# A depthwise convolution moved from VectorE to TensorE, with its LayerNorm spread over a loop and plain f32 decays

## The edit

The convolution becomes matrix products in plain f32. `u` of one tile of 128 channels is written to DRAM and read back as `u4`: 128 partitions are four time shifts of 32 channels, for each of four parts of the tile. For each part 8 products (`GROUPS`) of 32 output channels and 256 tokens sum the taps 4 at a time, with diagonal weight blocks `cw` prepared on the host; the 4 parts of a tile go to 4 groups of 32 output partitions. Tiles 0 and 1 are done between the `v` blocks of the own-token stage, tiles 2 and 3 in the loop's steps 2 and 3. ScalarE evacuates with the bias. The LayerNorm's steps move into the loop (steps 5 to 13), its last part stays behind it. The decays are summed from the unsplit `e_la` in plain f32; `la_hi` and `la_lo` go away.

```diff
+GROUPS, PARTS = 8, 4
+SHIFTS = 4
+STEP = P // SHIFTS
+CONV_AFTER = {"v0": 0, "v2": 1}
+CONV_TILE = {1: 2, 2: 3}
+CONV_NORM = {5: -1, 8: 0, 10: 1, 13: 2}
+ROWS_OUT = {14: 0, 16: 1, 18: 2, 20: 3}
+ROWS_BACK = {15: 0, 17: 1, 23: 2, 25: 3}
...
+            def rows_away(j):
+
+                proj_v.wait(sp, f"cv{j}")
+                zero_p.wait(sp, "u")
+                sp.dma_start(d_u[j], u[:, j]).then_inc(rows_out, 16)
+
+            def rows_again(j):
+
+                b = j // 2
+                if j == 0:
+                    wk_v.wait(sp, f"lo{KD - 1}")
+                    cb_p.wait(sp, "cb")
+                elif j == 2:
+                    gl_p.wait(sp, f"lev{L[-1]}")
+                else:
+                    conv_p.wait(sp, f"c{j - 1}")
+                sp.dma_start(cw[b][:].rearrange("p a m -> p (a m)"), d_cw[j]).then_inc(rows_back[b], 16)
+                sp.wait_ge(rows_out, 16 * (j + 1))
+                for s in range(SHIFTS):
+                    sp.dma_start(u4[b][s * STEP:(s + 1) * STEP], d_u[j].rearrange("(q c) t -> c q t", q=PARTS)[:, :, s:s + TH - 2]
+                                 ).then_inc(rows_back[b], 16)
...
             for n in range(RAW, len(STREAM)):
                 stream(STREAM[n])
+                if n in ROWS_OUT:
+                    rows_away(ROWS_OUT[n])
+                if n in ROWS_BACK:
+                    rows_again(ROWS_BACK[n])
                 if STREAM[n] in WV_AFTER:
                     gl_p.wait(sp, f"lev{L[-1]}")
+                    if STREAM[n] != WV_AFTER[0]:
+                        conv_p.wait(sp, f"c{CT - 1}")
...
-                    pool.tensor_tensor(la_lo[:, j % 2], e_la[:, j % 2], la_hi[:, j % 2].bitcast(F32), ALU.subtract).then_inc(ep_gl, 1)
...
+            def conv_out(j):
+
+                b = bank[6 if j < 2 else 3]
+                conv_p.wait(act, f"c{j}")
+                conv_a.done(act.activation(conv[:, j], b[:, j % 2 * OWN:(j % 2 + 1) * OWN], ACT.Identity, bias=vec("conv_b", j)), f"c{j}")
...
-                    act.activation(la_hi[:, j % 2], e_la[:, j % 2], ACT.Copy).then_inc(e_gh, 1)
...
-            def convolve(first, count):
-
-                for n in range(first, min(first + count, TAPS * CT)):
-                    k, j = divmod(n, CT)
-                    tap = vec("taps", k * CT + j)
-                    if k == 0:
-                        proj_v.wait(dve, f"cv{j}")
-                        ins = dve.tensor_scalar(conv[:, j], u[:, j, 0:OWN], tap, vec("conv_b", j), ALU.mult, ALU.add)
-                    else:
-                        conv_v.wait(dve, f"{j}t{k - 1}")
-                        ins = dve.scalar_tensor_tensor(conv[:, j], u[:, j, k:k + OWN], tap, conv[:, j], ALU.mult, ALU.add)
-                    conv_v.done(ins, f"{j}t{k}")
...
+                if i in CONV_NORM:
+                    conv_norm(CONV_NORM[i])
...
                 if l == 0:
-                    gain_v.wait(pe, "gain1")
+                    conv_a.wait(pe, "c1")
...
+            def convolve(j):
+
+                b, buf = bank[6 if j < 2 else 3], j // 2
+                pe.wait_ge(rows_back[buf], 16 * (SHIFTS + 1) * (j % 2 + 1))
+                if j == 0:
+                    gain_v.wait(pe, "gain1")
+                elif j == 2:
+                    proj_a.wait(pe, f"cg{CT - 1}")
+                else:
+                    conv_a.wait(pe, f"c{j - 1}")
+                for g in range(GROUPS):
+                    for q in range(PARTS):
+                        ins = pe.matmul(b[q * STEP:(q + 1) * STEP, j % 2 * OWN:(j % 2 + 1) * OWN], cw[buf][:, q * GROUPS + g],
+                                        u4[buf][:, q, SHIFTS * g:SHIFTS * g + OWN], start=g == 0, stop=g == GROUPS - 1,
+                                        skip_group_check=True)
+                conv_p.done(ins, f"c{j}")
...
-                terms = [(upto_r, i - 1)] * (i > 0) + [(later_r, i)]
+                terms = [(upto_c, i - 1)] * (i > 0) + [(later_c, i)]
                 for n, (mask, j) in enumerate(terms):
-                    pe.matmul(bank[2][:, 0:DK], mask[:], la_hi[:, j % 2], start=i == 0, stop=False, skip_group_check=True)
-                    ins = pe.matmul(bank[2][:, 0:DK], mask[:], la_lo[:, j % 2], start=False, stop=n == len(terms) - 1, skip_group_check=True)
+                    ins = pe.matmul(bank[2][:, 0:DK], mask[:], e_la[:, j % 2], start=i == n == 0, stop=n == len(terms) - 1,
+                                    skip_group_check=True)
...
+                if i in CONV_TILE:
+                    convolve(CONV_TILE[i])
...
+    cw = np.zeros((CT, SHIFTS, STEP, PARTS, GROUPS, STEP), np.float32)
+    taps = np.asarray(conv_w[0]).reshape(TAPS, CT, PARTS, STEP)
+    for k in range(TAPS):
+        for m in range(STEP):
+            cw[:, k % SHIFTS, m, :, k // SHIFTS, m] = taps[k, :, :, m]
```

More of the change, by code:

```diff
@@ L109 @@
 VECS = [("c", KD), ("sh1", KD), ("sc1", KD), ("sh2", KD), ("sc2", KD), ("g_mix", KD), ("g_ffn", KD), ("conv_b", CT),
-        ("ln_g", CT), ("ln_b", CT), ("gla_g", 1), ("taps", TAPS * CT)]
+        ("ln_g", CT), ("ln_b", CT), ("gla_g", 1)]
 COL, NCOL = {}, 0
@@ L158, in build_program @@
     d_wfo = dram("wfo", [FT, P, W])
+    d_cw = dram("cw", [CT, P, W])
+    d_u = dram("u_rows", [CT, P, TH + 1], kind="Internal")
     d_out = dram("y", [OWN, D], kind="ExternalOutput")
@@ L201, in build_program @@
         ones = r.put("ones", [P])
-        later_r = r.put("later_r", [P], F32R)
-        upto_r = r.put("upto_r", [P], F32R)
+        later_c = r.put("later_c", [P])
+        upto_c = r.put("upto_c", [P])
         a2 = r.put("a2_sb", [DK])
@@ L244, in build_program @@
         ones_r = r_xo.put("ones_r", [P], F32R)
-        e_ka = r_wka.put("e_ka", [2, KA])
+        u4 = [r_wka.put("u4a", [PARTS, TH - 2])]
+        cw = [r_wka.put("cwa", [PARTS * GROUPS, STEP])]
+        e_ka = r_wka.restart().put("e_ka", [2, KA])
         e_dec = r_wka.put("e_dec", [2, DK])
@@ L267, in build_program @@
         sh_bc = r_lq.restart().put("sh_bc", [KD, P])
+        u4.append(r_lq.restart(7744).put("u4b", [PARTS, TH - 2]))
+        cw.append(r_lq.put("cwb", [PARTS * GROUPS, STEP]))
         wv = r_lq.restart().put("wv_sb", [KD, HV])
@@ L299, in build_program @@
         upto = r_kn.put("upto_sb", [P])
-        r_u = Region(CT * (TH + OWN) * 4)
-        u = r_u.put("u", [CT, TH])
+        r_u = Region(CT * (TH + 1 + OWN) * 4)
+        u = r_u.put("u", [CT, TH + 1])
         conv = r_u.put("conv", [CT, OWN])
+        csq = r_u.restart().put("csq", [CT, OWN])
         x1 = r_u.restart().put("x1", [NCH, D])
@@ L306, in build_program @@
         masks = r_m.put("masks_sb", [(len(LEVELS) + 1) * NM], U8)
-        la_lo = r_m.restart().put("la_lo", [2, DK], F32R)
         sog = r_m.restart().put("sog", [CT, OWN])
-        r_s = Region(2 * OWN * 4 + 4 * HALO * 4)
+        r_s = Region(2 * OWN * 4)
         xrs = r_s.put("xrs", [TH])
-        la_hi = r_s.restart().put("la_hi", [2, DK], F32R)
-        csq = r_s.restart().put("csq01", [2, OWN])
-        csq = [csq[:, 0], csq[:, 1]] + [r_xo.restart(j * OWN * 4).put(f"csq{j + 2}", [OWN])[:] for j in range(2)]
+        csq = [csq[:, j] for j in range(CT)]
         g_tmp = nc.alloc_sbuf_tensor_at("g_tmp", [P, A * C], F32, offset=base + r_g.base + 5 * A * C * 4)
@@ L346, in build_program @@
         xown_in = sem("xown_in")
+        rows_out = sem("rows_out")
+        rows_back = [sem(f"rows_back{s}") for s in range(2)]
         out_done = sem("out_done")
@@ L352, in build_program @@
         set_a = Line(sem("set_a"), ["cact", "later", "upto", "ones"])
-        zero_p = Line(sem("zero_p"), ["qd", "st", "ql"])
+        zero_p = Line(sem("zero_p"), ["u", "qd", "st", "ql"])
         M01 = ["sc1", "sh1"]
@@ L372, in build_program @@
         og_a = Line(sem("og_a"), GATES)
-        conv_v = Line(sem("conv_v"), [f"{j}t{k}" for k in range(TAPS) for j in range(CT)])
+        conv_p = Line(sem("conv_p"), [f"c{j}" for j in range(CT)])
+        conv_a = Line(sem("conv_a"), [f"c{j}" for j in range(CT)])
         gl_p = Line(sem("gl_p"), ["z", "kn"] + [f"lev{l}" for l in L] + ["diag0", "diag1"])
@@ L386, in build_program @@
         e_g = Line(sem("e_g"), ["abs", "exp", "ln"])
-        e_e, e_aT, e_h, e_gh = sem("e_exp"), sem("e_aT"), sem("e_kdhi"), sem("e_gatehi")
+        e_e, e_aT, e_h = sem("e_exp"), sem("e_aT"), sem("e_kdhi")
         ev_g = Line(sem("ev_g"), ["min", "la"])
@@ L391, in build_program @@
         ev_k = sem("ev_k")
-        ev_lo, ep_gl = sem("ev_kdlo"), sem("ep_gatelo")
-        CONV_STEPS = [1, 2, 5, 3]
-        CONV_TILES = [i for i in range(4, PT + 1) if i not in BESIDE_TILE]
+        ev_lo = sem("ev_kdlo")
         ada_v = Line(sem("ada_v"), [f"{m}{k}" for m, k in SUMS])
@@ L514, in _ @@
         def _(pool):
+            zero_p.done(pool.memset(u[:, :, TH:TH + 1], 0.0), "u")
             zero_p.done(pool.memset(qd[:], 0.0), "qd")
@@ L603, in _ @@
             set_v.wait(act, "ones")
```

(51 more changed lines are left out.)

## What the kernel has to compute

```python
D_MODEL, SEQ, D_CONV, CONV_KERNEL = 1024, 2048, 512, 31

h = rms_norm(x, g_mix) * (1.0 + sc1) + sh1
cv, cg, q, k, v, og, a_low = split(h @ w_in)

u = cv * sigmoid(cg)
u = causal_depthwise_conv(u, conv_w, conv_b)          # 31 taps, 512 channels
y_conv = silu(layer_norm(u, ln_g, ln_b))

log_a = log_sigmoid(a_low @ w_a2 + b_a2) / GATE_TAU
o = gla_chunked(q, k, v, log_a)                       # decays: exp of sums of log_a
y_gla = rms_norm(o, gla_norm_g) * silu(og)

x = x + gt1 * (concatenate([y_conv, y_gla]) @ w_out)
x = x + gt2 * swiglu_ffn(rms_norm(x, g_ffn) * (1 + sc2) + sh2)
return rms_norm(x, g_final) * (1 + scf) + shf
```

## The kernel as it stood

| | before |
|---|---|
| measured time, median of 3 (range) | 533.71 us (529.63 to 559.72) |
| profiled execution, its time | 531.74 us |
| its span on the slowest core (core 4) | 530.2 us |
| spans of the 8 cores | 522.3 to 530.2 us |
| mean granted TensorE clock of cores 0 to 7 | 0.970, 0.967, 0.907, 0.907, 0.913, 0.917, 0.977, 0.968 |
| TensorE busy on core 4 | 462.3 us (87%), 2962 products |
| VectorE busy | 405.8 us (77%), 620 instructions |
| ScalarE, GpSimd busy | 271.9 us (51%), 50.7 us (10%) |
| VectorE's taps after the first (line 1114) | 56.5 us, 120 operations of 521 ns |
| GpSimd's `la_lo` | 21.5 us, 14 operations of 1535 ns |

### One profiled run, no edit

The page is one execution under the profiler, slowest core; times in us unless marked ns, Lnnn a source line. Parts: engine busy times, 40 slices in busy tenths (PEclk is TensorE's granted clock), DMA queues, the critical chain, the costliest instruction groups (busy, mean ns, idle before and its releaser), DMA issues.

```text
span 530.2 us, 9715 instructions; the slowest of 8 cores (522.3 to 530.2 us)
## 1 busy us (share of the span) xinstructions
PE 462.3 (87%) x2962; PEld 420.3 (79%) x2962; DVE 405.8 (77%) x620; ACT 271.9 (51%) x463; POOL 50.7 (10%) x43
## 2 busy tenths in 40 slices
PE   1719979998699999999987987899999999999991
PEld 0419979997598988888977766799999999999990
DVE  1787799968988799999994485688667776876537
ACT  1306759443457467666656725543635354353514
POOL 0002000000231131322300001200000000000003
PEclk9999988787677688889989999999999999999997
DMA  8999877562466556653323871399769977886302
GB/s 215 328 315 336 274 213 239 176 222 81 139 220 205 166 188 199 197 160 119 120 82 119 302 234 61 89 333 321 259 219 297 312 247 238 273 276 212 107 0 80
DMA packets 30148, 108.32 MB, mean 204 GB/s; under 512 B 3457, under 2 KB 4114, under 8 KB 29842
## 3 DMA queue, kind: packets, MB, share of 16 engines
q1 hardware_dynamic: 29106, 104.04, 60.5%
q10 hardware_dynamic: 992, 3.67, 2.0%
HBM read 106.64 MB, written 1.05 MB: 203 GB/s over the span
## 4 chain that ended last, share of the span: by engine, by line
PE 58%; DVE 16%; issue 13%; ACT 5%; DMA 4%; DVEq 1%; ACTq 1%; POOLq 0%; POOL 0%; SPq 0%
PE bank L1699 22%; PE bank L1348 9%; PE bank L1349 8%; PE bank L1350 8%; DMA ada<-ada 4%; DVE conv L1114 4%; DVE lo L865 2%; PE bank L1524 2%; PE bank L1434 2%; PE bank L1611 1%; DVE acc L882 1%; DVE e_ka L1158 1%; PE bank L1511 1%; PE bank L1363 1%; DVE e_la L1130 1%
## 5 line engine op out<-in xcount | busy, mean ns | idle before, releaser
L865 DVE TENSOR_TENSOR lo<-raw,hi 128x1024 fp32r<-128x1024 f32 x123 | 149.1, 1230 | 52.6 <-ACT hi L560 52.6
L560 ACT ACTIVATE hi<-raw 128x1024 fp32r<-128x1024 f32 x123 | 126.9, 1050 | 61.3 <-PE bank L1350 47.1
L1699 PE MATMUL bank<-h_hi,hi 128*128 128x256 f32 x352 | 98.4, 280 | 4.0 <-POOL h_lo L546 2.3
L1699 PE MATMUL bank<-h_hi,lo 128*128 128x256 f32 x352 | 98.0, 278 | 0.0
L1699 PE MATMUL bank<-h_lo,hi 128*128 128x256 f32 x352 | 97.9, 278 | 0.0
L1699 PEld LDWEIGHTS bank<-h_hi,hi 128*128 128x128 f32 x352 | 66.1, 188 | 5.7 <-issue 4.5
L1699 PEld LDWEIGHTS bank<-h_lo,hi 128*128 128x128 f32 x352 | 66.6, 189 | 0.9
L1699 PEld LDWEIGHTS bank<-h_hi,lo 128*128 128x128 f32 x352 | 66.2, 188 | 0.0
L1038 DVE SCALAR_TENSOR_TENSOR pacc<-ada_sb,cact,pacc 128x1024 f32<-128x1024 f32 x42 | 53.9, 1282 | 10.9 <-DMA ada_sb<-ada 9.7
L1114 DVE SCALAR_TENSOR_TENSOR conv<-u,vecs_sb,conv 128x256 f32<-128x256 f32 x120 | 56.5, 521 | 0.0
L1348 PE MATMUL bank<-h_hi,hi 128*128 128x256 f32 (+1 forms) x136 | 43.0, 316 | 3.5 <-DVE lo L865 3.3
(11 more groups left out here) (230 smaller groups left out, 970.6 us busy)
## 6 DMA issues: line engine op xcount, KB each, us to landing
ada_sb<-ada SPq DMA_DIRECT2D x48, 512.0 KB, 5.4
raw<-wfi SPq DMA_DIRECT2D x44, 512.0 KB, 4.9
raw<-wfo SPq DMA_DIRECT2D x22, 512.0 KB, 4.7
raw<-win SPq DMA_DIRECT2D x21, 512.0 KB, 5.9
ada<-ada SPq DMA_DIRECT2D x16, 512.0 KB, 6.6
raw<-xt SPq DMA_DIRECT2D x14, 512.0 KB, 4.1
raw<-xn SPq DMA_DIRECT2D x14, 512.0 KB, 4.2
raw<-wout SPq DMA_DIRECT2D x8, 512.0 KB, 3.8
```

The costliest lines, as they stand in the source:

```text
L560: act.activation(hi[:, n % SPLIT], raw[:, n % RAW], ACT.Copy).then_inc(split_hi, 1)
L865: dve.tensor_tensor(lo[:, n % SPLIT], raw[:, n % RAW], hi[:, n % SPLIT].bitcast(F32), ALU.subtract).then_inc(split_lo, 1)
L1699: ins = pe.matmul(bank[f % 3][:, o:o + OWN], w_part[:, s, c], h_part[:, k], start=o == k == n == 0, stop=k == KD - 1 and n == 2, skip_grou ...
```

## Timing with the edit

Change in run time: +3.5%.

The kernel got slower: 552.56 us median (547.05 to 555.73, 4 runs) against 533.61 us for the kernel before (4 runs), a ratio of 1.0346 with a 95% interval of 1.0221 to 1.0472. The profiled execution took 547.05 us.

The account below looks back on a forecast made before the run. The loop was taken as bound by VectorE on cores at full clock, by VectorE and TensorE on the others. 533 + 25 (products) - 20 (loop) - 12 (behind the loop) = about 526 us, range 504 to 556.

Parts of the forecast that it names:

- VectorE bounds the loop, so each tile falls to TensorE's pace, 1.6 us less.: Prefix loop: each of 14 tiles about 1.6 us less at full clock, little at 0.81; some 20 us in the mean.
- The plain products take the split out of the wait between gate and decays.: Loop: la_hi copy and la_lo subtraction leave the wait between gate and decays; TensorE gets some 6 us net.
- The products overlap by a factor of two to three, some 25 us.: Convolution on TensorE: 128 products, 58 us unoverlapped at full clock, cost some 25 us, half in own-token stage, half in loop.
- The transfers cost 5 MB that the loop's DMA share leaves room for.: Writing u out, reading it back shifted, with the matrices: 5 MB that fits the loop's DMA share; no time in the sum.
- The LayerNorm has been done early: 12 us less behind the loop.: Behind the loop: LayerNorm, with its table load and last part, done early; with the taps left over, 12 us less.
- The strongest way to the other side: Products do not overlap, TensorE gets some 60 us, the loop saves nothing at 0.81: about 570 us.

## Review

### Why the prediction was wrong

The forecast was 526 us, a gain; the kernel measured 552.56 us median against 533.61 (ratio 1.0346). **The largest single cause is the refill of the convolution's operand buffers through SyncE's one queue**: channel tiles 0 and 1 share a buffer, as do 2 and 3, so SyncE stands until a convolution is done before it loads the next, and what VectorE needs for the loop's first step is issued behind that load and in the crowd that follows it. With all 128 products kept and only the second fillings left out, the ratio fell from 1.0346 to 1.0151, about 10 us. The LayerNorm inside the loop cost some 8 us more (ratio 1.019 with it back behind the loop), the plain decays up to 4 (1.0278 with the split back). The intervals of these ratios overlap that of the changed kernel. The spans of the cores tell them apart better: without the second fillings the median of the eight fell from 543.8 to 532.5 us; with the LayerNorm back, that of cores 0 to 3 fell from 544.4 to 535.7. Where the LayerNorm and the decays were undone as well, the convolution on TensorE took 540.94 us with the refill and 521.97 and 523.58 us without it, less than the kernel before. So the costs together were more than the loss, and what the taps' removal gave back paid for a part.

**"VectorE bounds the loop, so each tile falls to TensorE's pace, 1.6 us less."** This step failed first. VectorE was busy 30.0 of 30 us, but much of that was filler. A step is one chain through the program order of VectorE, ScalarE and TensorE: `e_ka` (VectorE's first operation on a tile's projections), its transposition, decays, exponent, split of one tile, modulation, gate, split of the next tile, `e_ka` again. With 120 of the 124 taps left out and nothing put in their place, a step fell from 9.05 only to 8.0 us and the kernel by 2.5% (515.82 to 519.84 us); with 61 taps put back in the place behind `e_ka` the time stayed (515.6 to 521.54 us, 8.1 us a step). In that place VectorE waits for the decays anyway. The other 59 taps made the whole difference: about 12 us in the loop (124.7 to 126.0 us on the four cores with a mean clock near 0.97 before, 112.7 to 114.3 on six near 0.96 without the taps) and 2 us behind it, not the 20 us that the prediction set for the loop. Its own rows gave less than 20, too: TensorE idle for 4.03 of 30 us is 1.2 us of a step and 17 us in 14 steps at full clock, and no row stands behind the 1.6 us.

**"The plain products take the split out of the wait between gate and decays."** It was the wrong wait. GpSimd's `la_lo` ran beside TensorE's other work; the plain products stand in the chain, 1.04 us from first to last on the chain after the change. With the split back a clean step took 8.0 us, with plain products 8.8: most of what the missing taps gave in the loop (9.05 to 8.0) was handed back here. The longer products are only half of these 0.8 us: where the convolution alone was changed, VectorE took 2.39 us from `e_ka` to the next operation on the decays, instead of 2.75. The other 0.4 us are one VectorE split of a tile, 1.63 us for 1.22, because GpSimd's sum now runs beside it. The prediction counted some 6 us of TensorE for the plain decays and then left them out of its sum. Over the whole kernel the split was worth about 4 us by the ratios, with overlapping intervals; with the LayerNorm already back behind the loop the ratio hardly moved (1.019 to 1.0185), so the 4 us are not firm.

**"The products overlap by a factor of two to three, some 25 us."** The mechanism was right and the size too careful. A convolution of 64 instructions took 3.66 us at full clock, 57 ns each, while two plain instructions of the same 256 columns but full width take 0.43 us, 215 ns each, on the chain of core 6 of the changed kernel (start us, us, what):

```profile
303.95 0.43 PE bank L1678 x2
304.38 0.45 PE bank L1681 x4
```

So four groups of 32 columns run almost four at a time (215 / 57 = 3.8), and all four convolutions come to 14.6 us at full clock (18.3 us as they ran on core 0, two of them at a lower clock). The Trainium skill, "TensorE: Matmul & The Clock Gate", section "Part 3: Packing small matmuls — row/col tiling", gives 2.38 times for three column tiles; this trace agrees in kind, with 3.8 for four. That the products were overlapped did not make them free: with seven in eight left out the kernel got about 10 us faster, though a part of that is the refill, which then began 3 us sooner. The prediction put half of its 25 us ahead of the loop, and on core 0 the loop did start 11.4 us later. That agreement is luck: with all the products kept and no second fillings it started 3.1 us later.

**"The transfers cost 5 MB that the loop's DMA share leaves room for."** This term stood at nothing in the sum and was the dearest. The share was read in the wrong stage: it was 0.60 to 0.65 in the loop, but half of the transfers go ahead of the loop, and a transfer's place in SyncE's order was not asked about at all. On core 0 SyncE issued nothing from 91.5 to 103.2 us, and the DMA engines stood (busy share 0.01 from 99 to 103 us); then came a burst that filled them (0.98 from 107 to 115). The modulation matrix that VectorE needed next was issued 7.1 us later than before the change (107.31 for 100.20) and took 11.7 us to land, where it had taken 4.1. VectorE waited 12.39 us for it, and the first step of the loop started at 132.1 us instead of 120.7. Without the second fillings that wait was 0.26 us and the step started at 123.8. Leaving them out takes away both the wait in the queue and half of the convolution's transfers, and no run has the one without the other; by the trace each made about half of the delay on core 0. With seven in eight products left out, the matrix was issued 3.7 us later than before the change and still took 8.6 us to land, so the crowd costs time without the long wait.

**"The LayerNorm has been done early: 12 us less behind the loop."** Behind the loop it was 5.5 us on core 0 (75.4 to 69.9), of which putting the LayerNorm back cost only 2.7. Inside the loop its parts were set into the engines' order ahead of the gate: ScalarE waited 3.34 us for VectorE's centred tiles before it could start the gate, and steps of 8.8 us became 10 to 12. With the LayerNorm back behind the loop the loop was 14.3 us shorter on core 0, the kernel about 8 us faster.

The strongest way to the other side that the prediction named (products one after the other, some 570 us) was not what happened either.

### What to carry to other kernels

An engine that is busy all the time can still be waiting: look for fillers standing in the wait, and price a removal by what the engine's next instruction in order waits for, not by the busy share. When a stage's pace is a chain through several engines' program order, an instruction set into that order with a wait of its own (a LayerNorm part, a buffer refill on the queue that feeds everybody) can lengthen the chain by that wait, however idle its engine looks. Price a new transfer by the DMA share of the stage that it goes through, and by what is issued behind it on its queue. Whether a buffer of its own or another queue would have mended this kernel was not run.

### What the runs showed of the hardware

Plain f32 products of 256 columns that write four different groups of 32 output partitions started in bunches of four, some 7 ns apart, one bunch every 216 ns (core 0 after the change, first convolution): 57 ns each in the mean, 3.8 times as often as those of full width. Each product is two instructions (64 for the 32 of a channel tile).

VectorE's split of a tile (128x1024 f32) took 1.56 to 1.65 us in the loop when GpSimd's sum of 0.72 us ran beside it and 1.22 us in most other cases, on all eight cores after the change.

A wait of TensorE can be paid twice. After it had stood 4.21 us, the granted clock from 233 to 238 us on core 0 was 0.50, the lower of its two levels (1.2 of 2.4 GHz), where it was 1.00 from 210 to 219; and the second convolution, after 3.42 us of waiting, ran at 0.69 and took 5.28 us instead of 3.66. Busy time by stretch, core 0 after the change, columns as in the earlier trace rows:

```profile
112.30:117.60 5.30, 5.30 (x65) 2.86 (x66) 0.00 (x0) 0.00 (x0) 0.00 (x0) 0.69 0.95 235
...
210.00:219.00 9.00, 7.83 (x54) 6.93 (x54) 6.25 (x10) 5.63 (x12) 0.73 (x1) 1.00 0.83 266
233.00:238.00 5.00, 5.00 (x18) 4.42 (x18) 1.81 (x2) 1.99 (x4) 0.74 (x1) 0.50 0.37 110
```
